# One core, two chained blocks in float32: time mix's recurrence with its products regrouped and y summed in one PSUM bank, and the feed-forwards' loop shifted by one pair

### Which function is being tuned?

```python
def wkv7_scan(r, w, k, v, a, b):          # 16 heads of width 64
    def step(state, inp):
        r_t, w_t, k_t, v_t, a_t, b_t = inp
        sa = jnp.einsum('bhvk,bhk->bhv', state, a_t)
        state = (state * w_t[:, :, None, :]
                 + sa[..., None] * b_t[:, :, None, :]
                 + v_t[..., None] * k_t[:, :, None, :])
        y_t = jnp.einsum('bhvk,bhk->bhv', state, r_t)
        return state, y_t
...
def conv_ffn(h, w_up, conv_w, conv_b, w_down):   # 1024 -> 2 x 2816 -> 1024
    z = h @ w_up
    zp = jnp.pad(z, ((0, 0), (CONV_WIDTH - 1, 0), (0, 0)))
    z = sum(zp[:, j:j + S] * conv_w[j] for j in range(CONV_WIDTH)) + conv_b
    gate, val = jnp.split(z, 2, axis=-1)
    return (jax.nn.silu(gate) * val) @ w_down
...
def first_block(...):
    h = x
    h = h + sgu_mixer(...);   h = h + conv_ffn(...)      # layer 0
    h = h + rwkv7_mixer(...); h = h + conv_ffn(...)      # layer 1
    return rms_norm(h, norm_final_g)
```

### What was edited?

In the recurrence, "a" now holds only the four products that the right-hand side needs. The products of the state for y follow them into bank 3 and are left open; after the solve the products for the state go to bank 2 and are marked first ("s"), and y's other products are added in bank 3 on top of the open ones ("y"). ScalarE copies y out; the buffer Y1, VectorE's two copies into it and its addition for y are gone. In the fronts the products of two heads of a tile, which stand in the lower and upper 64 rows, are issued in turn into two banks, two banks in one step and none in the next, and the products of ZZ and VT change rows with every head. In the feed-forwards ScalarE's high part of pair i - 1 comes after both last taps of pair i, its SiLU after that, and VectorE's low part of pair i - 1 stands between the taps of pair i. Waits on "s" that guarded buffers become waits on "y".

```diff
 def front_pe
-    for hl in range(4):
-        j, r = 2 * q + hl // 2, 64 * (hl % 2)
+    for jl in range(2):
         for c in range(2):
-            b = take()
+            bs = [take(), take()]
             for n in range(4):
                 for left, p in ((K.KB, own), (K.B, across)):
-                    last = e.matmul(K.ps[p, b, ...], left[r:r + 64, j, f:f + 64], K.AR[r:r + 64, :, j, f:f + 64], ...)
-            last.then_inc(*K.solve_sum.mark(q, 2 * hl + c))
+                    for par in range(2):
+                        r = slice(64 * par, 64 * par + 64)
+                        last = e.matmul(K.ps[p, bs[par], ...], left[r, 2 * q + jl, f:f + 64], K.AR[r, :, 2 * q + jl, f:f + 64], ...)
+                        if n == 3 and left is K.B:
+                            last.then_inc(*K.solve_sum.mark(q, 4 * jl + 2 * c + par))
+            yield
             yield
...
-            for h in (0, 64):
-                for hl in range(4):
+            for hl in range(4):
+                for h in (0, 64):
 def recur_pe
-        for par in range(2):
-            for jl in range(2):
-                e.matmul(K.ps[P_, par, 64 * jl:...], K.AR[r, 0, j, f:f + 64], K.ST[r, jl], ...)
-                last = e.matmul(K.ps[r, par, 256 + 64 * jl:...], K.ST[r, jl], K.AR[r, 1, j, f:f + 64], ...)
+        for jl in range(2):
+            for par in range(2):
+                last = e.matmul(K.ps[P_, par, 64 * jl:...], K.AR[r, 0, 2 * q + jl, f:f + 64], K.ST[r, jl], ...)
         last.then_inc(*K.recur_sum.mark(q, ch, "a"))
+        if ch:
+            e.wait_ge(*K.act_recur(q, "y", ch - 1))
+        for jl in range(2):
+            for par in range(2):
+                e.matmul(K.ps[r, 3, 64 * jl:...], K.ST[r, jl], K.AR[r, 1, 2 * q + jl, f:f + 64], start=jl == 0, stop=False, ...)
...
-                e.matmul(K.ps[r, 3, 64 * jl:...], turned_keys(...), K.VU[:, c, par, jl], ...)
+                last = e.matmul(K.ps[r, 2, 256 + 64 * jl:...], turned_keys(...), K.VU[:, c, par, jl], ...)
+        last.then_inc(*K.recur_sum.mark(q, ch, "s"))
...
-                last = e.matmul(K.ps[r, 3, 128 + 64 * jl:...], K.VU[:, c, par, jl], z["RKB"][:, it, c], start=True, stop=True)
-        last.then_inc(*K.recur_sum.mark(q, ch, "s"))
+                last = e.matmul(K.ps[r, 3, 64 * jl:...], K.VU[:, c, par, jl], z["RKB"][:, it, c], start=False, stop=jl == 1, ...)
+        last.then_inc(*K.recur_sum.mark(q, ch, "y"))
 def recur_act
+        e.wait_ge(*K.recur_sum(q, ch, "y"))
+        e.activation(K.AR[:, 1, ...], K.ps[:, 3, 0:128]..., ACT.Copy).then_inc(*K.act_recur.mark(q, "y", ch))
 def recur_dve
-        for par in range(2):
-            e.tensor_copy(K.Y1[...], K.ps[..., par, 256:384]...)
...
-        e.tensor_tensor(K.AR[:, 1, ...], K.ps[:, 3, 128:256]..., K.Y1[:, :, :], ADD)
 def ffn_act
+    for i in range(FT):
+        if i in AHEAD:
+            next_high(K, e, K.first[up] + AHEAD[i])
+        last_tap(2 * i)
+        last_tap(2 * i + 1)
+        if i:
+            product_high(i - 1)
+        z = K.T[2 * i % 6]
+        e.wait_ge(*K.conv(up, 2 * i, 1))
+        e.activation(z, z, ACT.Silu)
 def ffn_dve
+        taps(2 * i)
+        if i:
+            x_low_dve(K, e, down, i - 1, K.T[(2 * i - 1) % 6], K.HH[l], K.HL[l])
+        taps(2 * i + 1)
+        e.tensor_tensor(z, z, K.T[2 * i % 6], MUL)           # gate of pair i
```

More of the change, by code:

```diff
@@ L348, in memory @@
         self.MT = [self.lay(x, (f"MT{i}", [128, 16, 64]))[0] for i, x in enumerate((ring0, q0 + 16384))]
-        self.ST, self.RH, self.VU, self.Y1, x = self.lay(
-            ring0 + 4096, ("ST", [128, 2, 64]), ("RH", [128, 2, 2, 64]), ("VU", [128, 2, 2, 2, 64]), ("Y1", [128, 2, 64]))
+        self.ST, self.RH, self.VU, x = self.lay(
+            ring0 + 4096, ("ST", [128, 2, 64]), ("RH", [128, 2, 2, 64]), ("VU", [128, 2, 2, 2, 64]))
         assert x <= ring0 + 8192
@@ L1093, in ffn_act, with last_tap @@
     norm_act(K, e, f"n_ffn{l}", up, [rows], K.first[up] + 2)
[L1094 to L1099, removed]
+    def last_tap(m):
+        u, f = up_use(K, l, m), m // 2 + (m % 2) * FT
         e.wait_ge(*(K.conv(up, m, "divided") if m < OPEN else K.gemm_sum(up, m)))
@@ L1105, in ffn_act, with product_high @@
         else:
-            e.wait_ge(*K.x_low(down, i - 3))
-        e.activation(z, K.ps[:, u % 8], ACT.Identity, bias=K.prm("cb", 44 * l + f), scale=K.prm("cw", (3 * l + 2) * 44 + f)).then_inc(
+            e.wait_ge(*K.x_low(down, m // 2 - 3))
+        e.activation(K.T[m % 6], K.ps[:, u % 8], ACT.Identity, bias=K.prm("cb", 44 * l + f), scale=K.prm("cw", (3 * l + 2) * 44 + f)).then_inc(
             *K.act_out.mark(up, m))
[L1109 to L1113, removed]
+    def product_high(i):
+        x_high_act(K, e, down, i, K.T[(2 * i + 1) % 6], K.conv(up, 2 * i + 1, "gate"), K.HH[l], [K.gemm_sum(up, OPEN - 1)])
+    for i in range(FT):
[7 more added lines that the diff above has]
+        e.wait_ge(*K.conv(up, 2 * i, 1))
+        e.activation(z, z, ACT.Silu).then_inc(*K.act_out.mark(up, 2 * i, "silu"))
+    product_high(FT - 1)
     for m in range(KT):
@@ L1133, in ffn_dve, with taps @@
         e.tensor_tensor(K.ps[:, u % 8], K.ps[:, u % 8], K.T[5], MUL).then_inc(*K.conv.mark(up, m, "divided"))
-    for m in range(2 * FT):
-        f, i = m // 2 + (m % 2) * FT, m // 2
-        u = up_use(K, l, m)
+    def taps(m):
+        u, f = up_use(K, l, m), m // 2 + (m % 2) * FT
         z, o = K.T[m % 6], K.ps[:, u % 8]
-        if m % 2 == 0 and i in AHEAD:
-            next_low(K, e, K.first[up] + AHEAD[i])
         e.wait_ge(*K.act_out(up, m))
@@ L1146, in ffn_dve @@
         K.board.empty(u, K.conv(up, m, 1))
[L1147 to L1151, removed]
+    for i in range(FT):
+        if i in AHEAD:
+            next_low(K, e, K.first[up] + AHEAD[i])
+        taps(2 * i)
+        if i:
+            x_low_dve(K, e, down, i - 1, K.T[(2 * i - 1) % 6], K.HH[l], K.HL[l])
+        taps(2 * i + 1)
+        z = K.T[(2 * i + 1) % 6]
+        e.wait_ge(*K.act_out(up, 2 * i, "silu"))
+        e.wait_ge(*K.conv(up, 2 * i + 1, 1))
+        e.tensor_tensor(z, z, K.T[2 * i % 6], MUL).then_inc(*K.conv.mark(up, 2 * i + 1, "gate"))
+    x_low_dve(K, e, down, FT - 1, K.T[(2 * FT - 1) % 6], K.HH[l], K.HL[l])
     for m in range(KT):
@@ L1605, in set_of, with head_items @@
     return K.sets[q % 3]
+def head_items(v):
+    hl = 2 * (v // 4) + v % 2
+    return slice(4 * hl, 4 * hl + 4), v // 2 % 2
 def turned_keys(K, q, c):
@@ L1682, in front_pe @@
                 for left, p in ((K.KB, own), (K.B, across)):
-                    last = e.matmul(K.ps[p, b, 128 * n:128 * n + 128].rearrange("p (a j) -> p a j", a=2), left[r:r + 64, j, f:f + 64],
-                                    K.AR[r:r + 64, :, j, f:f + 64], start=True, stop=True)
-            last.then_inc(*K.solve_sum.mark(q, 2 * hl + c))
+                    for par in range(2):
+                        r = slice(64 * par, 64 * par + 64)
+                        last = e.matmul(K.ps[p, bs[par], 128 * n:128 * n + 128].rearrange("p (a j) -> p a j", a=2),
+                                        left[r, 2 * q + jl, f:f + 64], K.AR[r, :, 2 * q + jl, f:f + 64], start=True, stop=True)
+                        if n == 3 and left is K.B:
+                            last.then_inc(*K.solve_sum.mark(q, 4 * jl + 2 * c + par))
+            yield
             yield
@@ L1720, in front_act @@
         e.wait_ge(*K.pool_solve(q - 2, "masked", 1, 5))
[L1721 to L1729, removed]
+    for v in range(8):
+        it, c = head_items(v)
+        across = slice(64 - 64 * c, 128 - 64 * c)
+        o = K.ps[:, solve_bank(s, v)].rearrange("p (n a j) -> p n a j", n=4, a=2)
+        e.wait_ge(*K.solve_sum(q, v))
+        e.activation(MT[across, it], o[across, :, 0], ACT.Copy).then_inc(*K.act_solve.mark(q, "m", v))
+        yield
     yield
@@ L1754, in front_dve @@
         e.wait_ge(*K.dve_scale(KT - 1, "bv"))
[L1755 to L1765, removed]
+    if q == 3:
+        e.wait_ge(*K.recur_sum(0, 7, "y"))
+    for v in range(8):
+        it, c = head_items(v)
+        own = slice(64 * c, 64 * c + 64)
+        o = K.ps[:, solve_bank(s, v)].rearrange("p (n a j) -> p n a j", n=4, a=2)
+        e.wait_ge(*K.act_solve(q, "m", v))
+        e.tensor_tensor(K.ZZ[own, it], o[own, :, 0], K.mask("stru", 4)[own], MUL).then_inc(*K.dve_solve.mark(q, "zz", v))
+        e.tensor_tensor(RKB[:, it, c], o[:, :, 1], K.mask("incu", 4), MUL).then_inc(*K.dve_solve.mark(q, "rkb", v))
+        K.board.empty(("solve", SOLVE_AT[s] + v), K.dve_solve(q, "rkb", v))
+        yield
     yield from nothing(4)
@@ L1891, in recur_pe @@
         e.wait_ge(*(K.dve_recur(q, "st", ch - 1) if ch else K.dve_recur(q, "zero")))
-        for par in range(2):
-            r = slice(64 * par, 64 * par + 64)
-            for jl in range(2):
-                j = 2 * q + jl
-                e.matmul(K.ps[P_, par, 64 * jl:64 * jl + 64], K.AR[r, 0, j, f:f + 64], K.ST[r, jl], start=True, stop=True)
```

(46 more changed lines are left out.)

### What does the profiler show before the change?

The page is one execution under the profiler, slowest core; times in us unless marked ns, Lnnn a source line. Parts: engine busy times, 40 slices in busy tenths (PEclk is TensorE's granted clock), DMA queues, the critical chain, the costliest instruction groups (busy, mean ns, idle before and its releaser), DMA issues. The chain is left out here.

```text
span 2547.0 us, 32582 instructions
## 1 busy us (share of the span) xinstructions
PE 2224.2 (87%) x13786; PEld 1627.7 (64%) x13786; DVE 1172.0 (46%) x1828; ACT 899.3 (35%) x1398; POOL 165.3 (6%) x175
## 2 busy tenths in 40 slices
PE   8999999976999886799999989977897878888875
PEld 8777888855766775577888867766876333333331
DVE  4457565347465565576664341846545211111112
ACT  5344443237653222453443244644323111111111
POOL 0000000000001110000000000000420111101111
PEclk9899999988999887799999999975898899999988
DMA  5122222322210101122222323120114899999996
GB/s 204 67 78 88 85 97 90 96 87 91 83 67 13 20 15 51 58 100 83 99 88 87 107 83 124 66 67 14 30 40 188 353 419 418 409 407 401 405 411 235
DMA packets 107542, 377.27 MB, mean 148 GB/s; under 512 B 55008, under 2 KB 55792, under 8 KB 68736
## 3 DMA queue, kind: packets, MB, share of 16 engines
q1 hardware_dynamic: 85264, 294.34, 31.4%
q10 hardware_dynamic: 9744, 69.21, 6.5%
q0 software_dynamic: 12384, 11.58, 1.5%
HBM read 375.31 MB, written 27.53 MB: 158 GB/s over the span
## 5 line engine op out<-in xcount | busy, mean ns | idle before, releaser
L599 PE MATMUL ps<-xh,wh 128*128 128x512 f32 x1224 | 488.6, 399 | 61.4 <-DVE wl L563 41.5
L600 PE MATMUL ps<-xl,wh 128*128 128x512 f32 x1224 | 484.4, 396 | 0.0
L601 PE MATMUL ps<-xh,wl 128*128 128x512 f32 x1224 | 483.3, 395 | 0.0
L563 DVE TENSOR_TENSOR wl<-raw,wh 128x2048 fp32r<-128x2048 f32 (+2 forms) x123 | 255.1, 2074 | 280.3 <-ACT wh L557 280.3
L3626 PE MATMUL ps<-egu,XT 128*64 128x512 f32 x1088 | 273.8, 661 | 84.6 <-DMA egu<-e_up 79.0
L599 PEld LDWEIGHTS ps<-xh,wh 128*128 128x128 f32 x1224 | 234.6, 192 | 123.3 <-DVE wl L563 50.4
L601 PEld LDWEIGHTS ps<-xh,wl 128*128 128x128 f32 x1224 | 234.4, 191 | 50.3
L600 PEld LDWEIGHTS ps<-xl,wh 128*128 128x128 f32 x1224 | 235.1, 192 | 48.8 <-issue 0.2
L3626 PEld LDWEIGHTS ps<-egu,XT 128*64 128x64 f32 x1088 | 94.6, 151 | 240.3 <-issue 229.0
L557 ACT ACTIVATE wh<-raw 128x2048 fp32r<-128x2048 f32 (+2 forms) x123 | 212.7, 1730 | 90.4 <-PE ps L1082 69.2
L3644 DVE TENSOR_TENSOR HIDT<-ps,SIL 128x256 f32<-128x256 f32 x34 | 14.4, 425 | 351.7 <-ACT SIL L3636 351.7
(11 more groups left out here) (558 smaller groups left out, 3468.6 us busy)
## 6 DMA issues: line engine op xcount, KB each, us to landing
egu<-e_gate SPq DMA_DIRECT2D x68, 1024.0 KB, 14.1
egu<-e_up SPq DMA_DIRECT2D x68, 1024.0 KB, 24.9
ed<-e_down ACTq DMA_DIRECT2D x64, 1024.0 KB, 11.0
raw<-up SPq DMA_DIRECT2D x44, 1024.0 KB, 4.9
raw<-down SPq DMA_DIRECT2D x32, 704.0 KB, 4.1
raw<-rwkv_kr SPq DMA_DIRECT2D x8, 1024.0 KB, 4.8
raw<-in_dn SPq DMA_DIRECT2D x8, 1024.0 KB, 4.9
raw<-sgu_v SPq DMA_DIRECT2D x4, 1024.0 KB, 10.2
```

Source lines behind the costliest of these rows:

```text
L563: e.tensor_tensor(K.WL[s][:, 0:n], K.RAW[r][:, 0:n], K.WH[s][:, 0:n].bitcast(F32), SUB).then_inc(*K.w_low.mark(i))
L599: e.matmul(o, h[:, q, k], x_high[:, k], start=k == 0, stop=False)
L600: e.matmul(o, h[:, q, k], x_low[:, k], start=False, stop=False)
L601: last = e.matmul(o, l[:, q, k], x_high[:, k], start=False, stop=k == KT - 1)
```

### How fast was the old version?

| what | number |
|---|---|
| time, median of three runs | 2534.87 us |
| span of the profiled execution | 2547.0 us |
| TensorE busy over the span | 2224.2 us (87%) |
| mean granted TensorE clock over the span | 0.912 |
| stage of the recurrence, 845 to 1057 us: TensorE, VectorE, ScalarE busy | 158.75, 131.85, 62.84 us of 212 |
| granted clock in that stage | 0.74 |
| fronts 0 and 1 before it, 780 to 845 us: TensorE busy, granted clock | 60.90 us of 65, 1.00 |
| inside the second up projection, 1200 to 1300 us: TensorE busy, granted clock | 100.00 us of 100, 1.00 |

### What did the forecast say?

The recurrence was taken as bound by a chunk's dependency chain, the feed-forwards by TensorE apart from waits on split weights. Savings of 22, 8 and 5 us sum to 35, less a little for a lower clock: 2502 us, range 2484 to 2522.

### Did it help?

The edit saved 1.1% of the run time.

The changed kernel took 2512.71 us, the median of four runs (2506.69 to 2521.65); the kernel before took 2539.33 us beside it, now the median of four runs (2534.08 to 2547.94). The ratio is 0.9887, with a 95% interval of 0.9865 to 0.9909, so the change makes the kernel 0.9 to 1.35% faster, 27 to 29 us.

The account below looks back on a forecast made before the run.

Parts of the forecast that it names:

- the likeliest case: Whole kernel: faster by over 1%, chance 0.68, against 0.28 for within 1% and 0.04 for slower by over 1%.
- The feed-forwards, forecast at 5 us: Both feed-forwards: the shifted loop splits weights sooner after a pair and saves half of each 4.8 us wait, 5 us.
- a microsecond was feared lost: Passage to the down projection, where 1.6 us is waited already: up to a microsecond of the feed-forwards' saving given back.
- The recurrence, forecast at 22 us: Recurrence: state's sum and right-hand side wait for eight records, not sixteen; 0.7 us for each of 32 chunks, 22 us.
- The forecast for this clock: Recurrence at the full clock: the two shorter waits in a chunk together save about 0.55 us.
- The fronts, forecast at 8 us: Fronts: alternating rows helps their products by a third, two fronts stand ahead of the recurrence, part is hidden; 8 us.
- The way to a slower end: Recurrence: back-to-back banks delay "u" and TensorE waits for ScalarE's copy of y; 32 chunks gain 0.8 us each, 2561 us.

### Why was the prediction right in its range and wrong in its terms?

The prediction said 2502 us (2484 to 2522), 0.68 for faster by over 1%. Measured were 2512.71 us and 1.1% less than before (0.9 to 1.35%). Direction and range held, and the likeliest case by the measured ratio, though its interval reaches just under 1%. The sum of 35 us, against 27 measured between the two traces, was made of three terms: two were too large, one was too small, and that the sum came out as near as it did is luck.

**What made the kernel faster.** A little more than half is the feed-forwards' shifted loop, 13.7 us of the 27.1 by the traces. In each of the two feed-forwards TensorE waited once for 4.8 us for split weights and then worked for some us at half its clock (3.1 us in the first, 4.3 in the second), which cost 1.6 and 2 us more; the shifted loop takes both away. The rest is time mix: 7.3 us by the shorter chain and the copies, 4.9 us by the fronts' order. With this loop alone the kernel took 2527.35 us beside 2546.23 (ratio 0.9926); with the change to time mix alone 2532.44 us (ratio 0.9949).

**The feed-forwards, forecast at 5 us: mis-sized.** The step was that the loop "should save half" of a 4.8 us wait in each. It saved all of it, and the half clock behind it, which the prediction left out: 6.5 us in the first up projection and 7.2 us in the second, by the traces of before and of this loop alone. The waits at the passage to the down projection, where a microsecond was feared lost, fell from 1.6 to 1.1 and 0.7 us. The mechanism, a sooner split, was only half the matter. Moving one split by a pair in the old loop left the time where it was (ratio 0.9999) with a wait of 3.8 us. What counts, by the traces, is that ScalarE and VectorE stand idle for each other less within a pair (4.3 us for one without a split in place of 6.6, and 6.6 with a split in place of 9.9), so that they work off the norm's backlog before TensorE runs out of weights. In the second up projection, at a granted clock of 0.77 after the stall, TensorE needed 9 us for what it does in 7 at 1.00. The Trainium skill, in "TensorE: Matmul & The Clock Gate", section "Part 1: The HAM clock gate", says that the array's clock is throttled by default and that activity releases it; the trace agrees, with 0.50 from 1178.3 to 1185.1 us, where TensorE had been idle from 1176.0 to 1180.8, and 1.00 once it had been at work again.

**The recurrence, forecast at 22 us: wrong by a factor of three.** The step was that each of 32 chunks loses 0.7 us since its chain is shorter. The chain did get shorter as computed: where TensorE had nothing woven in, at half its clock, a chunk fell from 5.13 and 5.16 to 4.20 and 4.21 us, 0.45 us between the state and the right-hand side and 0.48 us between that and the state's sum. But the recurrence as a whole lost 9.0 us, and 7.3 us with the fronts left as they were. Both engines work in the order of their program, and their queues hold another group's front or back between the chunk's steps. Three ways in which the gain was hidden can be read off:

- Beside a back, in chunks 5 to 7 of groups 0 to 2, TensorE is nearly full with the back's products. The products for y were moved behind those for the state, not taken away, so its queue is as long as before. The state's sum did come 0.50 us after the first product for it in place of 0.77, but a step behind it came 0.2 to 0.3 us later, and 4.53, 5.20 and 4.14 us became 4.49, 5.15 and 4.09. The forecast for this clock was 0.55 us in each. The kernel before, beside a back:

```profile
882.00:890.00 8.00, 7.60 (x235) 7.33 (x231) 5.85 (x16) 1.67 (x5) 0.00 (x0) 1.00 0.01 2
```

- In chunk 1 of groups 0 and 1 the sum into the state stands in VectorE's queue behind the solver's rows. In the changed kernel the products for it had started at 849.36 us, and VectorE took it up at 852.77, right after a copy of the rows (below). The chunk stayed at 9.8 to 9.9 us. The prediction had VectorE's two copies into Y1 count in such a chunk; they are gone, but VectorE stood idle 0.95 us there for ScalarE's copy of a front's bank, 0.41 before, and the chunk gained nothing.

```profile
849.36 0.69 PE L1936 MATMUL ps<-VU,H 128*64 128x64 f32 x8
...
852.48 0.38 DVE L1806 COPY rw1X<-rw1X 128x256 f32<-128x256 f32 x1
852.77 0.28 DVE L1995 TENSOR_TENSOR ST<-ST,ps 128x128 f32<-128x128 f32 x1
```

- In chunk 4 of group 2 the recurrence came sooner to the start of back 3, whose inverse blocks travel by DMA on their own time: TensorE waited 2.0 us for them, a wait that it didn't have before, and the chunk took 8.35 us in place of 7.21.

```profile
964.59 1.97 PE L1832 MATMUL ps<-TN,tmp 64*64 64x64 f32 x32 [2.00 <-DMA TN<-rw3xd]
```

What the recurrence saved came in chunks 1 to 7 of group 3, beside the group norm (3.2 us), in chunks 1 to 3 of group 2, which have no front beside them (2.8 us), and in chunk 2 of groups 0 and 1 (3.3 us), where it is the fronts' order: with the old order put back that chunk took 7.31 us, 7.34 before. That the weaving hid the gain was tried by taking it away: with nothing woven in, seven steps of a group took 29.9 to 30.1 us in the changed kernel and 36.8 to 37.0 in the kernel before, 6.8 to 7.1 us less, against 1.8 to 2.8 us less when woven. One caution: the unwoven groups ran at a granted clock of 0.50 throughout and the woven ones at 0.50 to 1.00, where a shorter chain saves less. With the forecast's own 0.55 us for a chunk at the full clock, an estimate, seven steps would still be 3.9 us shorter, so the clock alone doesn't explain it.

**The fronts, forecast at 8 us: half that.** The step was that turning the rows helps by a third and that part of it is hidden. While they ran, the products with turned rows were twice as fast as before: TensorE started four records in 0.107 us instead of two, and its busy time from front 0 to the first sum fell from 61.88 to 55.18 us. Of this 3.2 us counted ahead of the recurrence and 1.7 us within it, by the kernel with the old order put back (2519.77 us). The rest ahead of the recurrence went into waits: 2.3 us in two waits for VectorE to empty the banks, where there was one of 0.8, and 2.3 us for the first back's inverse blocks, which come by DMA and were not waited for before. In the changed kernel TensorE was also granted 0.50 for 3.4 us, 783.8 to 787.2 us, among these products, which it was not before. Records of the fronts before and after, from the timelines at the same clock:

```profile
782.49 0.27 PE L1683 MATMUL ps<-AR,H 64*64 64x128 f32 x1
782.50 0.27 PE L1683 MATMUL ps<-AR,KB 64*64 64x128 f32 x1
782.60 0.27 PE L1683 MATMUL ps<-AR,H 64*64 64x128 f32 x1
782.60 0.27 PE L1683 MATMUL ps<-AR,KB 64*64 64x128 f32 x1
```

```profile
781.79 0.30 PE L1701 MATMUL ps<-AR,KB 64*64 64x128 f32 x2
781.84 0.28 PE L1701 MATMUL ps<-AR,H 64*64 64x128 f32 x2
781.90 0.30 PE L1701 MATMUL ps<-AR,KB 64*64 64x128 f32 x2
781.95 0.28 PE L1701 MATMUL ps<-AR,H 64*64 64x128 f32 x2
```

The products of one row half already overlapped in pairs by their columns; with both halves in turn all four 64x64 parts of the array work at once. The Trainium skill, in "TensorEngine Tiling (Array Packing)", section "Tiling Modes", has four independent tiles of 64x64 that can load weights and multiply in parallel; the trace agrees, with twice the rate in float32.

**The way to a slower end did not come.** TensorE was said to wait for ScalarE's copy of y in each chunk, and the solved values ("u") to be held up by two banks in one step. In a chunk with nothing woven in the copy ran from 957.03 to 957.31 us, while the next chunk's first products started at 957.27, ahead of those that need it, and TensorE stood idle before the products that need it in none of the 32 chunks. The two banks did hold "u" up in chunk 2 of group 0: it started 1.45 us after the right-hand side was ready, where that had been 1.04. But the step without a bank gave back more: the products for the state started 0.05 us after VU was ready, where it had been 1.22.

To read the total alone as a forecast that held would thus teach the wrong lesson: 15 us too much on the chain, 3 us too much on the fronts and 9 us too little on the feed-forwards gave a sum that was only 8 us too large.

### What carries over to other kernels?

A shorter dependency chain pays in full only where its engines have nothing else in their queues. Before multiplying a saving by the number of rounds, sort the rounds by what is woven into them; here the forecast was made for 32 chunks, and only 7 of the 31 steps between them became shorter by 0.8 us or more.

A wait of TensorE in a stretch that is otherwise full may cost more than its own length, as what follows can run at a lower clock (here 1.6 and 2 us on top of 4.8). If it comes from engines that hand a tile to and fro, shift the loop by a round, so that each has work while the other is busy, before moving the one late item.

When two changes go in together, time each alone. Landmarks of the traces that lie close around the change, which repeat far better than whole runs, then say where each acts.

### What did the runs show that was not expected?

- Chunk times repeat to about 0.01 us between kernels that share the code: 4.53, 5.20 and 4.14 us with the kernel before and again with only the feed-forwards changed. Yet the stretch up to the first down projection took 421.3, 414.9, 415.8 and 421.3 us in four kernels that are the same up to there (the changed one, the one with the old fronts, the one with only the feed-forwards' loop, and the unwoven changed one). Whole spans and long stretches mislead at this size; short stretches around the change repeat within a few tenths of a us.
- Of TensorE's clock: the six group-norm products in chunk 0 of group 3 stood in a stretch with a granted clock of 1.00 before (6.69 us) and of 0.78 after (7.92 us), and with the old fronts, again at 1.00, the chunk took 6.23 us. The kernel with time mix alone changed repeats the 7.92 us at 0.78. So a gain of 0.46 us in that chunk became a loss of 1.23 with the clock, by no work of its own; why the clock fell there in these kernels and not in the others was not tried.
- In the unwoven kernels TensorE was busy for 65 and 78% of group 0's stretch (24.16 of 37.00 us and 23.44 of 29.90) and was granted 0.50 throughout.
